# A hybrid encoder layer on eight cores: the next sequence's q and k weights are asked for later, and TensorE's waits for emptied banks are listed once per bank

## What was changed

Three edits:

- In `pe_scores`, the second score group of each pair waits for its bank only if no earlier group of this mixer has waited for the same bank and count.
- In `pe_mixer`, the waits that stand ahead of the scores (32 for q and k, and 16 for the values in branch A) are replaced by one wait per bank, for the highest count.
- In `pool_program`, GpSimd waits, behind its wait for the last down matmul, also for the last normed row of the next sequence. What it does next, asking for `w_qk` and writing ones and zeros (`pool_mixers`), comes after that.

```diff
@@ pe_scores
         b, g = F["sc", s, mixer, n]
-        pe.wait_ge(s_free[b], g)
+        if n % 2 == 0 or (b, g) not in [F["sc", s, mixer, m] for m in range(1, n, 2)]:
+            pe.wait_ge(s_free[b], g)
@@ new, ahead of pe_mixer
+    def last_freed(keys):
+
+        counts = {}
+        for key in keys:
+            b, g = F[key]
+            counts[b] = max(counts.get(b, 0), g + 1)
+        return [(s_free[b], g) for b, g in sorted(counts.items())]
@@ pe_mixer
-        for hp in range(4):
-            for tcn in range(4):
-                pe.wait_ge(*freed(("qk", s, mixer, hp, 0, tcn)))
-                pe.wait_ge(*freed(("qk", s, mixer, hp, 1, tcn)))
+        used = [("qk", s, mixer, hp, qk, tcn) for hp in range(4) for qk in range(2) for tcn in range(4)]
+        if mixer:
+            used += [("v", s, 1, r) for r in range(16)]
+        for evacuated in last_freed(used):
+            pe.wait_ge(*evacuated)
         if mixer == 0:
             pe.wait_ge(s_pad, 10 * s + 9)
         else:
             pe.wait_ge(s_rotk, 64 * (s + 1))
             pe.wait_ge(s_rotq, 128 * (s + 1))
-            for r in range(16):
-                pe.wait_ge(*freed(("v", s, 1, r)))
@@ pool_program
             pool.wait_ge(s_dn, 16 * (s + 1))
+            if s + 1 < NSEQ:
+                pool.wait_ge(s_hb, ln_index(s + 1, 0, 15) + 1)
```

## The program it belongs to

```python
def _trunk(x, c, ...):
    ...
    h = _rms_norm(x, g_mix_pre[l]) * (1 + sc1) + sh1
    x = x + gt1 * _rms_norm(_token_mixer(h, w_in[l], ...), g_mix_post[l])
    h = _rms_norm(x, g_ffn_pre[l]) * (1 + sc2) + sh2
    x = x + gt2 * _rms_norm(_conv_ffn(h, ...), g_ffn_post[l])

def _token_mixer(h, w_in, rpb, w_branch_a, w_branch_b, w_out):
    proj = jnp.einsum("bsd,de->bse", h, w_in)
    qa, ka, va, qb, kb, vb, ga, gb = jnp.split(proj, IN_SPLITS, axis=-1)
    ...
    ya = _dilated_mixture_attention(qa, ka, _heads(va, N_HEADS_A))
    yb = _neighbourhood_attention(_heads(qb, N_HEADS_B), ...)
    merged = jax.nn.sigmoid(ga) * (ya @ w_branch_a) + jax.nn.sigmoid(gb) * (yb @ w_branch_b)
    return jnp.einsum("bsd,de->bse", merged, w_out)
```

## Baseline

| what | value |
|---|---|
| time, median of 3 runs | 3383.3 us (3381.53 to 3384.32) |
| profiled execution: its own time | 3402.47 us |
| profiled execution: span of the slowest core (core 4) | 3400.9 us |
| spans of the other seven cores | 3357.4 to 3369.6 us |
| TensorE busy, core 4 | 3116.9 us, 92% |
| VectorE, ScalarE, GpSimd busy | 53%, 42%, 22% |
| granted TensorE clock, mean of core 4 / the others | 0.972 / 0.978 to 0.980 |
| TensorE's waits for y (L560 on L1233), cores 0, 1, 2, 3, 5, 6, 7 | 20.1, 26.9, 24.5, 25.6, 26.7, 21.9, 23.9 us |
| `w_qk` load of 4 MB at the start of a sequence, issue to landing | median 17.7 us |
| the longest `w_qk` load of core 4 | 43.7 us |
| `x_next` load, median of 32 | 4.3 us |

### Its profile

The page is one execution under the profiler, slowest core; times in us unless marked ns, Lnnn a source line. Parts: engine busy times, 40 slices in busy tenths (PEclk is TensorE's granted clock), DMA queues, the critical chain, the costliest instruction groups (busy, mean ns, idle before and its releaser), DMA issues.

```text
span 3400.9 us, 52691 instructions; the slowest of 8 cores (3357.4 to 3400.9 us)
## 1 busy us (share of the span) xinstructions
PE 3116.9 (92%) x18692; PEld 1612.6 (47%) x18692; DVE 1800.2 (53%) x2422; ACT 1441.5 (42%) x1939; POOL 752.6 (22%) x470
## 2 busy tenths in 40 slices
PE   2879899979999989999997999995999999799999
PEld 1344584434444435577443444442547644344444
DVE  2422345657776543335566777552333456677732
ACT  2343473335443215456334444321546633454421
POOL 2413210013332011321002433101132101233310
PEclk9989899989999989999998999997999999899999
DMA  7784645332424773336243341677334724233142
GB/s 163 153 174 109 142 98 143 73 108 38 87 41 106 195 195 99 84 102 147 85 107 80 50 74 32 165 192 150 85 84 103 174 59 109 62 62 63 32 118 106
DMA packets 234637, 361.13 MB, mean 106 GB/s; under 512 B 163968, under 2 KB 176784, under 8 KB 227344
## 3 DMA queue, kind: packets, MB, share of 16 engines
q1 hardware_dynamic: 213072, 240.59, 25.5%
q0 software_dynamic: 20736, 116.04, 19.9%
q10 hardware_dynamic: 576, 1.12, 0.1%
HBM read 373.71 MB, written 76.75 MB: 132 GB/s over the span
## 4 chain that ended last, share of the span: by engine, by line
PE 71%; DMA 12%; DVE 6%; ACT 5%; issue 4%; POOL 2%; SPq 1%; DVEq 0%; ACTq 0%; POOLq 0%
PE ps L724 27%; PE ps L572 10%; PE ps L698 8%; DMA x_next<-x 4%; PE ps L676 4%; PE ps L691 4%; PE ps L599 4%; PE ps L747 4%; PE ps L629 3%; PE ps L601 3%; PE ps L560 3%; ACT squares L793 1%; DMA y<-x 1%; DVE h_rows L1025 1%; DVE x_next L1021 1%
## 5 line engine op out<-in xcount | busy, mean ns | idle before, releaser
L724 PE MATMUL ps<-hT,w_up 128*128 128x512 bf16 x4224 | 918.4, 381 | 5.5 <-ACTq L444 5.5
L724 PEld LDWEIGHTS ps<-hT,w_up 128*128 128x128 bf16 x4224 | 414.6, 98 | 508.7 <-issue 14.6
L1207 DVE SCALAR_TENSOR_TENSOR t_val<-ps,spt,t_val 128x384 f32<-128x384 f32 (+3 forms) x528 | 359.7, 744 | 199.1 <-ACT t_val L928 191.9
L838 ACT ACTIVATE exp<-ps 128x1024 bf16<-128x1024 f32 (+7 forms) x432 | 381.2, 889 | 179.8 <-PE ps L601 165.6
L1260 POOL TENSOR_TENSOR gT<-t_gate,t_val 128x1024 bf16<-128x1024 f32 x132 | 308.6, 2353 | 423.5 <-DVE t_gate L1207 401.4
L747 PE MATMUL ps<-w_down,gT 128*128 128x512 bf16 x1824 | 394.3, 379 | 3.3 <-DMA w_down<-w_down 2.4
L1207 DVE SCALAR_TENSOR_TENSOR t_gate<-ps,spt,t_gate 128x384 f32<-128x384 f32 (+3 forms) x528 | 359.6, 744 | 30.8 <-ACT t_gate L928 23.2
L698 PE MATMUL ps<-hT,w_gate 128*128 128x512 bf16 x1536 | 346.7, 379 | 0.0
L572 PE MATMUL ps<-hT,w_qk 128*128 128x512 bf16 x1536 | 332.5, 379 | 0.0
L747 PEld LDWEIGHTS ps<-w_down,gT 128*128 128x128 bf16 x1824 | 178.2, 98 | 219.5 <-issue 5.2
L928 ACT ACTIVATE t_gate<-ps,spt 128x1024 f32<-128x1024 f32 x132 | 158.5, 1204 | 229.9 <-POOL gT L1260 174.3
(11 more groups left out here) (185 smaller groups left out, 3651.2 us busy)
## 6 DMA issues: line engine op xcount, KB each, us to landing
w_up<-w_up POOLq DMA_DIRECT2D x66, 512.0 KB, 6.2
x_merge<-x SPq DMA_DIRECT2D x48, 512.0 KB, 5.4
x<-x_merge SPq DMA_DIRECT2D x48, 512.0 KB, 2.7
x<-x SPq DMA_DIRECT2D x48, 512.0 KB, 3.5
y<-x SPq DMA_DIRECT2D x48, 512.0 KB, 4.5
x_next<-x SPq DMA_DIRECT2D x32, 512.0 KB, 4.3
rden<-rden_rows SPq DMA_DIRECT2D x24, 512.0 KB, 6.3
w_gate<-w_gate POOLq DMA_DIRECT2D x24, 512.0 KB, 9.2
```

Of the source, the lines that this page charges most:

```text
L724: i = pe.matmul(bank(4 * half + tcn), lhsT=wup[u % 3][:, half * 1024 + k * 128:half * 1024 + k * 128 + 128], rhs=hT[:, k * S + tcn * 512:k ...
L838: act.activation(out=tap(expb[p % NEXP], 1024, 0, [(512, 2), (1, cols)]), in_=bankap(b, 0, [(512, 2), (1, cols)]), func=AF.Exp, scale=0.12 ...
L1207: return dve.scalar_tensor_tensor(out=t[:, lo:hi], in0=bank(b, src, hi - lo), scalar=w, in1=t[:, lo:hi], op0=ALU.mult, op1=ALU.add)
```

## On the chip

Change in run time: +1.6%.

In the four runs of each kernel on one chip, the changed kernel took 3440.62, 3443.9, 3746.78 and 3853.76 us, the kernel before 3381.53 to 3384.32 us. The other two against before give a ratio of 1.0165, 95% interval 1.0108 to 1.0223: about 1.7% slower, by two runs of the changed kernel. The profiled execution took 3443.9 us.

The account below looks back on a forecast made before the run. The prediction took TensorE (92% busy) as the bound, so its stops count. It summed 3383.3 us before, less 13 for the hand-overs and 2 for the shorter wait lists, to 3368 us, range 3350 to 3383.

Parts of the forecast that it names:

- x_next would no longer wait behind the weights, and TensorE would resume 11 us sooner.: First hand-over to the next sequence: x_next lands some 11 us sooner, TensorE resumes its value projection near 1225, not 1235.91.
- the stop after six rows: Value projection at both hand-overs, waiting for the last y row: 54.6 us in two on core 4, 20.1 to 26.9 elsewhere.
- The y stores queue behind the weights, VectorE has four buffers, so TensorE stops at row 12.: Value projection at the first hand-over: TensorE stops again until about 1244, values end at 1251 instead of 1255.4.
- 4 to 11 us come back per hand-over, 13 us in the sum for the two.: Value projections at the two hand-overs: 9 to 21 us back in all, more possible at core 4's second; 13 summed.
- A 43.7 us weight load is the way to slower, 3400 us, and slower has a chance of 0.1.: One hand-over: load slow as in core 4's second, y and value stores behind it, values some 20 us later; chance 0.1.
- The shorter lists of waits help by 1 to 2 us.: Before branch A's first scores: 5.1 us of issue shrinks, but 4.0 us on the v_near load follow; 1 to 2 gained.

## Looking back

### Why the prediction was wrong

The forecast was 3368 us, 15 us faster. The measured ratio was 1.0165, some 56 us slower.

**The main cause.** The change makes one semaphore, that of the last normed row, release two transfers together: SyncE's transpose of that row and, 0.46 us behind it, GpSimd's 4 MB load of the q and k weights. When the weights' first packet comes while a large part of the transpose's 1024 packets is unsent, both crawl, with everything that follows them. That happened in 5 of 16 hand-overs of the profile after, with 372 to 988 packets left, and the weights took 35.4 to 53.4 us; in the other 11 (27 to 107 left) they took 15.6 to 17.6 us. Over the change, the kernel before and six variants, 128 hand-overs, 14 transposes were cut with 372 or more packets left (six of them on cores that ran at a granted clock of 0.92 to 0.96), and those 14 loads were the only ones to take over 27 us. Before, it was 1 of 16. The slowest core was hit at both hand-overs: its value projections ended 68.2 and 73.3 us after the last down matmul (first q and k matmul less last down matmul), where the hand-overs without a late load took 36.9 to 45.0 us, and it took 3442.4 us. Against core 0 of the same execution (3354.4 us) it lost 19 us ahead of the first hand-over, 61 us in the two hand-overs and 8 us elsewhere.

**What shows it.** With GpSimd waiting for the transpose's landing, 0 of 16 loads were late and the ratio was 0.9996; with the y stores put back beside the weights in that kernel, still 0 of 16 and 1.0016. With SyncE's last x1 load held back until the last normed row was written, so that the transpose was asked for only 0.05 us ahead of the weights and began behind them, and all else as in the change, 0 of 16 and 0.9986. With GpSimd's new wait alone 3 of 16 were late and the ratio was 1.0036 (0.9998 to 1.0074), and with TensorE's lists of waits alone 0 of 16 and 1.0028 (0.9985 to 1.007). Of the core spans in the runs behind these ratios, 7 of 16 were over 3395 us for the change, 5 of 32 for the new wait alone, 2 of 88 for the kernel before beside it, and none of 64 with the transpose behind the weights. So late loads, and the slow cores that go with them, follow from when the weights are asked for against the transpose; that the new wait alone makes up the whole 1.65% is not shown.

Step by step:

- *x_next would no longer wait behind the weights, and TensorE would resume 11 us sooner.* Right. On the slowest core before, TensorE resumed 25.4 us after the start of its value projection (1235.91 - 1210.56), on the slowest core after 12.8 us (1231.89 - 1219.12). At the first hand-over the stop after six rows fell from 12.1 to 14.8 us to at most 3.2 us on seven cores; on core 1, whose load was late, it was 15.9 us.
- *The y stores queue behind the weights, VectorE has four buffers, so TensorE stops at row 12.* Right. On core 0 it stopped there for 7.8 us, resumed at 1228.84 and reached q and k at 1238.57, 38.7 us after the last down matmul against 42.7 before.
- *4 to 11 us come back per hand-over, 13 us in the sum for the two.* Too much even without a late load (and twice 4 to 11 is 8 to 22, where the forecast said 9 to 21). First hand-overs without a late load took 36.9 to 39.4 us instead of 42.0 to 45.3, so some 5 us came back; the second ones took 41.5 to 45.0 us where most had taken 41.8 to 42.9, so nothing did. There the weights' request, behind the last normed row, came 11.3 to 15.2 us behind the last down matmul (7.4 to 10.2 at those first ones), and both stops stood: 3.1 to 5.3 us for y and 5.1 to 6.9 us for the value rows.
- *A 43.7 us weight load is the way to slower, 3400 us, and slower has a chance of 0.1.* The failed step: the sum has no term for late loads, and the runs showed 5 of 16 late. The mechanism was named, and its price too (values 20 us later, 3400 us; measured 13 to 35 us over the 44.2 us median of before at first hand-overs). But I took the load as one bad draw of 16 that the change leaves alone. The change does not leave it alone: in the trace before, a transpose (of row 14) was asked for 0.73 us ahead of just that load, and 496 of its packets were left when the weights began. At three other hand-overs it was asked for 0.47 to 0.91 us ahead too, and had 22 to 35 left, so that order makes the cut possible and not certain. At the first hand-overs GpSimd's request came 0.6 to 3.6 us ahead of the transpose, which then went behind. The change turns a varying distance into a fixed 0.46 us, at the dangerous order, on all cores. With 5 hits in 16 and the slowest of eight cores counting, slower was the likely outcome.
- *The shorter lists of waits help by 1 to 2 us.* Not borne out. In sequence 0 the idle time before the first scores fell from 3.4 to 1.7 us (branch B) and from 5.1 to 0.6 us (branch A). But the wait on v_near that follows in branch A rose from 0 to 4.9 us on the eight cores before to 5.8 to 11.9 us after: from the last value matmul to the first one on v_near the median over the cores was 15.1 us before, 18.1 us after and 18.5 us with the shorter lists alone, so nothing of the 4.5 us came back. In sequences 1 and 2 the gap of branch B rose, from 1.86 to about 2.5 us. The bank emptied last, bank 1, now stands second in a list of eight sorted by bank, and the six waits behind it are still to be passed when it is free; before, it stood last. Six at the 0.07 to 0.11 us each that the two gaps of sequence 0 give (1.7 us for 24 fewer waits, 4.5 us for 40) make 0.4 to 0.7 us, the size of the rise; the list in another order wasn't tried. The time of that half alone can't be told from before.

The second hand-over of core 4 before, the one with the 43.7 us load (start, length, work, idle before and releaser):

```profile
2289.55 1.24 SPq L1644 DMA_TRANSPOSE hT<-h_rows  x1
...
2290.28 0.53 POOL L1286 DMA_DIRECT2D w_qk<-w_qkv  x1 [140.03 <-PE ps L747]
...
2339.87 10.30 PE L560 MATMUL ps<-w_v_b,hT 128*128 128x512 bf16 x39 [39.78 <-DVE x L1233]
```

TensorE's waits of core 0 after, ahead of the first scores of sequence 0, first branch B and then branch A (releaser: total us, times, longest us):

```profile
PE ps L600 <- issue: 1.7, 1, 1.7
```

```profile
PE ps L630 <- DMA v_near<-v_rows: 8.1, 1, 8.1
PE ps L600 <- issue: 0.6, 1, 0.6
```

The Trainium skill, page "DMA: Bandwidth & Descriptors", section "Queues, rings and completion order", says that each DMA engine takes turns between the queues that have work, a whole packet at a time. That agrees with the small packets of a cut transpose: up to 1239 ns at the median of a stretch, about one weight packet (1226 ns), where they take 18 ns alone. Taking turns with packets as short as these would not make a weight packet last 21 us; why it did stays open.

**What stays open.** Why a cut transpose holds the weight packets for 20 us wasn't tried by itself. Nor is it known why in the change 5 of 16 are cut at the same 0.46 us. The traces show only how much of the transpose was out at the weights' first packet, which came 1.3 to 2.2 us behind their request in the late cases and 2.0 to 2.1 us in the others: it was the transpose that was behind, and what held it before that moment isn't known. The size of the loss varies with how many cores, and which, are hit: 1.65% for the change, and 0.4% for its wait alone in a comparison on another occasion, where no core took over 3412.4 us. The two intervals don't meet, and the whole change was not run again beside its parts, so it isn't settled whether the occasion, or the shorter lists together with the wait, makes up the difference. And with GpSimd waiting for the transpose's landing, two of 56 core spans (seven runs) were still over 3395 us; what held them isn't known.

### What to carry to other kernels

Don't let the event that releases a DMA transpose also release a large load from another queue: wait for the transpose's landing, or have the load out first. (Here both did away with the late loads, and neither made the kernel faster than before: 0.9996 and 0.9986.) A single outlier in a trace before (one wait of 39.8 us where the others were 15 us at most) deserves a look at what distinguishes it, since a change may make it the rule, and on eight cores with the slowest counting a chance of 1 in 16 per hand-over already matters. In a list of waits, put the one satisfied last at its end: here the gap grew by 0.6 us with it second of eight, though that was not tried by itself.

### What the runs showed of the hardware

- When the start of a 4 MB load cut a transpose of 128x1024 bf16 with 372 or more of its 1024 packets left, that load took 27.9 to 53.4 us in place of 13.9 to 17.8, at 17 to 42 GB/s in the worst stretch; single 16384-byte packets took 21 us in place of 1.2.
- A transpose asked for behind the load, or only 0.05 us ahead of it, was held back: in the trace looked at its packets came mostly when the load was nearly through. On the 16 hand-overs with 0.05 us it landed in 14.7 to 18.3 us, against 3.1 to 4.6 us where the weights waited for it, and the load was not slowed (13.9 to 16.0 us).
- TensorE passes waits that are already satisfied at about 0.1 us each: ahead of the scores of sequence 0, (5.1 - 0.6) / 40 in branch A and (3.4 - 1.7) / 24 in branch B.
